# A fused encoder layer on eight cores: another order of the first weight units

## The edit

The first half of the memory keys (eight wide units) becomes units 0 to 7 with no own unit among them; behind them come four own units, then the second half among the rest of the cq jobs, then the values with gate jobs shifted by one, so that eight own units move from the first section to behind av. The memory tokens are loaded around units 0 to 6, x_own before unit 7 instead of before unit 0, the memory caches and x at later units. The first `LEAD` units are split ahead of the loops. The memory norm now comes first and the own norm second, so the indices of their signals change places.

```diff
--- before.py
+++ after.py
@@ -58,8 +58,8 @@
 O_CQ = O_IK + 72
 O_G = O_CQ + 1024
 
-START = 2
-MEM_AT = (1, 3, 5, 8, 11)
+START = 4
+MEM_AT = (0, 1, 2, 4, 6)
 C_IK, C_IF, C_IW = 256, 320, 336
 AK_COLS = C_IW + IH
 
@@ -125,9 +125,9 @@
     k, v = ([Job(n, n, i, KT) for i in range(2)] for n in ("mem_k", "mem_v"))
     br = [[Job("own", f"br{b}", n, 8) for n in range(4)] for b in range(3)]
     ak, av = Job("ctx", "ak", 0, KT, AK_COLS), Job("ctx", "av", 0, KT, 256)
-    order = (mixed([*cq, g[8]], k, START) + mixed([g[9], *iq, *aq], v)
-             + mixed([*g[10:12], g[4]], [ak, av], 4)
-             + mixed([*g[5:8], *g[0:2], *mq, *g[2:4], *br[2], *mo], mk + mv)
+    order = ([k[0]] * k[0].length + mixed(cq, [k[1]], START) + mixed([g[8], *iq, *aq], v)
+             + mixed([*g[9:12]], [ak, av], 4)
+             + mixed([*g[4:8], *g[0:2], *mq, *g[2:4], *br[2], *mo], mk + mv)
              + mixed([*br[1], *br[0]], [])
              + mixed(own("out", 4) + own("up", 2 * FB) + own("down", 4, FF // P), []))
     for u, j in enumerate(order):
@@ -155,9 +155,8 @@
 
 
 OWN = [j for j in JOBS if j.kind == "own"]
-X_AT = tuple(job("mem_k", 0).last + n for n in (20, 28))
-CACHE_AT = job("mem_k", 1).units[2]
-FIRST_WIDE = job("mem_k", 0).first
+X_AT = tuple(job("mem_k", 0).last + n for n in (36, 44))
+CACHE_AT = job("mem_k", 1).last
 
 
 FLOATS = {u: j.tiles * j.cols for j in JOBS for u in j.units}
@@ -240,17 +239,17 @@
         return unit + len(groups) * gap
 
     k0 = job("mem_k", 0)
-    put(2, ("own_squares", 0))
-    put(5, ("sums", 0), ("rms", 0))
-    for n, u in enumerate(k0.units):
-        put(max(u - LEAD, 0), ("mem_split", 2 * n), ("mem_split", 2 * n + 1))
-    for n, t in enumerate(MEM_AT[1:]):
-        put(t + 3, ("mem_squares", n))
-    assert MEM_AT[-1] + 4 < k0.last
-    put(k0.last - 2, ("sums", 1), ("rms", 1))
-    put(k0.last + 3, ("sums", 2), ("rms", 2))
+    for n in range(LEAD, k0.length):
+        put(n - LEAD, ("mem_split", 2 * n), ("mem_split", 2 * n + 1))
+    for n, t in enumerate((0, 1, 3, 5)):
+        put(t, ("mem_squares", n))
+    put(k0.last - 2, ("own_gain", 0))
+    put(k0.last - 1, ("sums", 0), ("rms", 0))
+    put(k0.last + 1, ("own_squares", 0))
+    put(k0.last + 4, ("sums", 1), ("rms", 1))
+    put(k0.last + 7, ("sums", 2), ("rms", 2))
     for n in range(2):
-        put(job("mem_v", 0).first + 6 + 3 * n, ("mem_k_add", n))
+        put(job("mem_v", 0).first + 10 + 3 * n, ("mem_k_add", n))
     for n in range(4):
         put(X_AT[n // 2] + 2 + 4 * (n % 2), ("x_squares", n))
         put(X_AT[n // 2] + 4 + 4 * (n % 2), ("x_gain", n))
@@ -580,7 +579,7 @@
         def _(sp):
             sp.dma_start(gcols[:, :, :].rearrange("p g k -> p (g k)"), a["gain_cols"]).then_inc(s.gains_in, 16)
             for j in range(NU):
-                if j == 0:
+                if j == 7:
                     sp.dma_start(xo[:, :, :].rearrange("p k t -> p (k t)"), a["x_own"]).then_inc(s.x_in, 16)
                 if j in MEM_AT:
                     n = MEM_AT.index(j)
@@ -703,11 +702,11 @@
                 one = ones[:, 0:1]
                 if i == 0:
                     pe.wait_ge(s.consts_in, 16)
+                    pe.wait_ge(s.mem_sum, 1)
+                    last = mm(M[2][:, 0:NMEM], ones, memsq[:, :])
+                elif i == 1:
                     pe.wait_ge(s.own_squares, 1)
                     last = mm(M[0][0:HB, 0:1], sqd[:, :], one)
-                elif i == 1:
-                    pe.wait_ge(s.mem_sum, 1)
-                    last = mm(M[2][:, 0:NMEM], ones, memsq[:, :])
                 elif i == 2:
                     for t in range(2):
                         last = mm(M[1][:, t:t + 1], memsq[:, t * P:t * P + P], one)
@@ -985,7 +984,7 @@
                 act.copy(xhi[:, k, :], xr[:, k, :]).then_inc(s.xc_hi, 1)
 
             def rms(i):
-                v, n = ((v1, HB), (vr, P), (vm_, P), (vx, P), (v2, HB), (vf, P))[i]
+                v, n = ((vr, P), (v1, HB), (vm_, P), (vx, P), (v2, HB), (vf, P))[i]
                 act.wait_ge(s.var, i + 1)
                 act.activation(v[0:n, 1, :], v[0:n, 0, :], ACT.Sqrt).then_inc(s.root, 1)
 
@@ -1008,7 +1007,7 @@
                         ins = act.activation(out, in_, ACT.Copy, scale=SCALE[j.name])
                     else:
                         v = v2 if j.name == "up" else v1
-                        act.wait_ge(s.inv, 5 if j.name == "up" else 1)
+                        act.wait_ge(s.inv, 5 if j.name == "up" else 2)
                         ins = act.activation(out, in_, ACT.Identity, scale=v[0:m, 2, :])
                     ins.then_inc(s.evicted, 1)
                     return
@@ -1158,7 +1157,10 @@
 
             act.wait_ge(s.gains_in, 16)
             act.activation(sq_part[:, 0:KT], gcols[:, 1, :], ACT.Identity)
-            assert FIRST_WIDE >= LEAD
+            for u in range(LEAD):
+                mem_split(2 * u)
+                mem_split(2 * u + 1)
+                split(u)
             stages = {"c_back": c_back, "mem_split": mem_split, "mem_squares": mem_squares, "x_squares": x_squares, "x_split": x_split, "rms": rms, "root_table": root_table, "evict": evict, "take": take, "gate": gate,
                       "c_scores": c_scores, "c_turn": c_turn, "c_values": c_values, "gate_rows": gate_rows, "index_key": index_key,
                       "keys": keys, "index": index, "q_scores": q_scores, "q_turn": q_turn, "q_values": q_values, "own_rows": own_rows, "decay_exp": decay_exp,
@@ -1191,6 +1193,10 @@
                 dve.scalar_tensor_tensor(mlo[:, k, :], mem_raw[:, k, :], gcols[:, 1, k:k + 1], f32(mhi[:, k, :]),
                                          ALU.mult, ALU.subtract).then_inc(s.mem_lo, 1)
 
+            def own_gain(_):
+                dve.wait_ge(s.x_in, 16)
+                dve.tensor_tensor(xst[:, :, :], xo[:, :, :], over_tokens(gcols[:, 0, :], R), ALU.mult).then_inc(s.x_st, 1)
+
             def own_squares(_):
                 own_.did(dve.tensor_tensor(xsq[:, :, :], xo[:, :, :], xo[:, :, :], ALU.mult))
                 own_.settle()
@@ -1235,8 +1241,8 @@
 
             def rms(i):
 
-                v, n = ((v1, HB), (vr, P), (vm_, P), (vx, P), (v2, HB), (vf, P))[i]
-                total = (M[0][0:HB, 0:1], M[2][:, 0:NMEM], M[1][:, 0:2], M[1][:, 0:2], M[0][0:HB, 0:1], M[1][:, 0:RF])[i]
+                v, n = ((vr, P), (v1, HB), (vm_, P), (vx, P), (v2, HB), (vf, P))[i]
+                total = (M[2][:, 0:NMEM], M[0][0:HB, 0:1], M[1][:, 0:2], M[1][:, 0:2], M[0][0:HB, 0:1], M[1][:, 0:RF])[i]
                 dve.wait_ge(s.summed, i + 1)
                 dve.tensor_scalar(v[0:n, 0, :], total, 1.0 / D, EPS, ALU.mult, ALU.add).then_inc(s.var, 1)
                 dve.wait_ge(s.root, i + 1)
@@ -1529,9 +1535,11 @@
             for n in range(2):
                 dve.memset(G[n][0:ODD, :], 0.0).then_inc(s.x_st, 1)
             dve.wait_ge(s.gains_in, 16)
-            dve.wait_ge(s.x_in, 16)
-            dve.tensor_tensor(xst[:, :, :], xo[:, :, :], over_tokens(gcols[:, 0, :], R), ALU.mult).then_inc(s.x_st, 1)
-            stages = {"c_turn": c_turn, "mem_split": mem_split, "own_squares": own_squares, "mem_squares": mem_squares, "x_squares": x_squares, "x_gain": x_gain, "x_split": x_split, "rms": rms, "evict": evict, "mem_k_add": mem_k_add, "take": take,
+            for u in range(LEAD):
+                mem_split(2 * u)
+                mem_split(2 * u + 1)
+                split(u)
+            stages = {"c_turn": c_turn, "mem_split": mem_split, "own_gain": own_gain, "own_squares": own_squares, "mem_squares": mem_squares, "x_squares": x_squares, "x_gain": x_gain, "x_split": x_split, "rms": rms, "evict": evict, "mem_k_add": mem_k_add, "take": take,
                       "add": add, "conv": conv, "gate_value": gate_value,
                       "finish": finish, "c_scores": c_scores, "gate_scan": gate_scan, "index_key": index_key,
                       "index": index, "select": select, "q_scores": q_scores, "row_cols": row_cols,
```

## What the kernel has to compute

```python
xn = rmsnorm(x, g_mix)
(mq, mk, mv, mo, mi, mf, aq, ak, av, iq, ik, iw, cq, gt) = split_in(xn @ w_in)
mkv = rmsnorm(mem_prompt, g_mem) @ w_mem_kv          # 256 memory tokens, 2048 -> 1024 keys | 1024 values
branch_a = mlstm(mq, mk, mv, mi, mf) * sigmoid(mo)
branch_b = dsa_attention(aq, iq, iw, ak, av, ik)     # top-k chosen keys
branch_c = softmax(cq @ mem_k.T * 256**-0.5) @ mem_v
h = x + (sum_b sigmoid(gt_b) * (branch_b @ w_branch[b])) @ w_out
y = h + (silu(gate) * value) @ w_down                # gate, value: conv3(rmsnorm(h) @ w_up)
```

## Baseline

| | us |
|---|---|
| median of 3 runs (lowest to highest) | 974.36 (973.99 to 974.8) |
| the profiled execution | 975.15 |
| its span on the slowest core (all cores: 965.6 to 973.4) | 973.4 |
| PE busy | 794.8 (82%) |
| DVE busy | 264.2 (27%) |
| ACT busy | 216.5 (22%) |
| chain that ended last | DMA 57%, PE 37% |
| read from HBM | 315.69 MB, 326 GB/s over the span |

### Profiler output for the unedited kernel

The page is one execution under the profiler, slowest core; times in us unless marked ns, Lnnn a source line. Parts: engine busy times, 40 slices in busy tenths (PEclk is TensorE's granted clock), DMA queues, the critical chain, the costliest instruction groups (busy, mean ns, idle before and its releaser), DMA issues.

```text
span 973.4 us, 9770 instructions; the slowest of 8 cores (965.6 to 973.4 us)
## 1 busy us (share of the span) xinstructions
PE 794.8 (82%) x3876; PEld 367.0 (38%) x3876; DVE 264.2 (27%) x588; ACT 216.5 (22%) x396; POOL 31.2 (3%) x64
## 2 busy tenths in 40 slices
PE   3899999999999999999978777776767676666665
PEld 1667555566444555555323221222222222121111
DVE  1662552524266333232321121111111111000001
ACT  1541432445232232232100111111111111000000
POOL 1000001112000000001000000000000000000000
PEclk8999999999999999999999999999999999999999
DMA  8999999899999999999999999999999999999993
GB/s 257 324 340 338 337 333 339 269 312 319 325 343 341 339 339 341 335 335 340 339 339 338 315 338 341 339 344 334 343 342 337 340 339 340 333 336 345 340 328 121
DMA packets 47877, 318.15 MB, mean 327 GB/s; under 512 B 5824, under 2 KB 6287, under 8 KB 11480
## 3 DMA queue, kind: packets, MB, share of 16 engines
q1 hardware_dynamic: 46168, 312.12, 95.4%
q0 software_dynamic: 1664, 5.41, 1.7%
HBM read 315.69 MB, written 1.82 MB: 326 GB/s over the span
## 4 chain that ended last, share of the span: by engine, by line
DMA 57%; PE 37%; DVE 2%; SPq 2%; ACT 1%; issue 1%; DVEq 0%; ACTq 0%
DMA w_raw<-in_w_pairs 39%; PE bank L632 36%; DMA w_raw_more<-in_w_pairs 15%; DMA w_raw<-in_w 2%; PE bank L635 1%; SPq L596 1%; DVE w_lo L1181 1%; ACT w_hi L963 1%; SPq L601 0%; SPq L588 0%; DVE mem_row_rms L1243 0%; DVE score L1423 0%; DVE score L1411 0%; DVE top L1421 0%; DVE mem_kT L1271 0%
## 5 line engine op out<-in xcount | busy, mean ns | idle before, releaser
L632 PE MATMUL bank<-w_raw,x_own_gained 128*45 128x512 f32 x660 | 159.0, 609 | 10.4 <-DMA w_raw<-in_w 10.4
L632 PE MATMUL bank<-w_raw,h_gained 128*45 128x512 f32 x480 | 116.8, 607 | 52.3 <-DMA w_raw<-in_w_pairs 50.4
L1181 DVE TENSOR_TENSOR w_lo<-w_raw,w_hi 128x1024 fp32r<-128x1024 f32 (+1 forms) x75 | 88.6, 1187 | 167.2 <-ACT w_hi L963 166.1
L963 ACT CAST w_hi<-w_raw 128x1024 fp32r<-128x1024 f32 (+1 forms) x75 | 75.6, 1014 | 139.0 <-DMA w_raw<-in_w_pairs 102.9
L632 PE MATMUL bank<-w_raw,y_product 128*43 128x512 f32 x272 | 65.3, 600 | 34.4 <-DMA w_raw<-in_w_pairs 34.3
L1330 DVE SCALAR_TENSOR_TENSOR conv<-u,conv_cols,conv 128x43 f32<-128x43 f32 x88 | 17.3, 260 | 224.8 <-ACTq L1062 224.8
L632 PE MATMUL bank<-w_hi,x_hi 128*128 128x512 f32 (+2 forms) x192 | 74.0, 386 | 4.9 <-DVE w_lo L1181 4.7
L632 PEld LDWEIGHTS bank<-w_raw,h_gained 128*45 128x45 f32 x480 | 26.8, 121 | 129.4 <-DMA w_raw<-in_w_pairs 62.4
L632 PEld LDWEIGHTS bank<-w_raw,x_own_gained 128*45 128x45 f32 x660 | 36.4, 121 | 88.7 <-issue 69.0
L632 PE MATMUL bank<-w_hi,x_lo 128*128 128x512 f32 (+2 forms) x192 | 69.4, 361 | 0.0
L632 PE MATMUL bank<-w_lo,x_hi 128*128 128x512 f32 (+2 forms) x188 | 68.0, 362 | 0.0
(11 more groups left out here) (294 smaller groups left out, 842.3 us busy)
## 6 DMA issues: line engine op xcount, KB each, us to landing
w_raw<-in_w_pairs SPq DMA_DIRECT2D x232, 1024.0 KB, 19.6
w_raw_more<-in_w_pairs SPq DMA_DIRECT2D x26, 1024.0 KB, 23.2
w_raw_late<-in_w_pairs SPq DMA_DIRECT2D x22, 1024.0 KB, 18.1
w_raw<-in_w SPq DMA_DIRECT2D x20, 512.0 KB, 14.6
w_raw<-in_w SPq DMA_DIRECT2D x8, 344.0 KB, 9.7
x_raw<-in_xT SPq DMA_DIRECT2D x2, 1024.0 KB, 20.4
mem_raw<-in_memT SPq DMA_DIRECT2D x3, 512.0 KB, 18.8
cache_mem_kT<-in_cache_mem_kT POOLq DMA_DIRECT2D x1, 1024.0 KB, 11.2
```

The source lines that it names most:

```text
L632: return pe.matmul(out, lhsT, rhs, start=first, stop=last)
L963: act.copy(whi[:, n % NH, 0:FLOATS[u]], raw_of(u)).then_inc(s.w_hi, 1)
L1181: dve.tensor_tensor(lo_of(u), raw_of(u), f32(whi[:, n % NH, 0:FLOATS[u]]), ALU.subtract).then_inc(s.w_lo, 1)
```

## Measured

Slower: a run takes 0.98% more time than it did.

| | before | changed |
|---|---|---|
| median, us (lowest to highest, 4 runs each) | 974.17 (973.68 to 974.8) | 984.69 (984.04 to 985.26) |
| the profiled execution, us | 975.15 | 985.26 |
| its span on the slowest core | 973.4 | 983.5 |
| PE busy | 794.8 (82%) | 816.9 (83%) |
| DVE / ACT busy | 264.2 / 216.5 | 263.7 / 216.9 |

The ratio is 1.0098, interval [1.0079, 1.0116]: 1% slower, against a forecast of 0.5% faster. Four chips were used.

The account below looks back on a forecast made before the run. The weight stream was taken as the bound, with holes where full buffers wait for TensorE. Half of a lead of about 9 us was to reach them: 974.4 - 4.5 = 969.9 us, predicted 970 us, range 965 to 977.

Parts of the forecast that it names:

- Its one way to a slower kernel: Between 20 and 45 us eight lone key units run the stream dry; with the later stall, near 978 us; slower 0.19.
- TensorE's work moves forward: At the start: first key half begins at 11 to 12 us, memory values near 79 us instead of 100 us.
- The holes get smaller: At 180 to 190 and 200 to 220 us: stream holes of 3.6 and 1.4 us shrink as TensorE gets ahead.
- The size, 4.5 us: Half of TensorE's lead reaches the holes in the weight stream, taking 4.5 us off the kernel's time.
- a lead of 9 us: After the first section: 21 us earlier, less 12.4 us of stream for eight later own units, about 9 us ahead.

## Looking back

### Why the prediction was wrong

**The main cause.** The kernel got slower because the granted clock of TensorE fell to 0.81 of full speed on a pair of cores, from about 46 to 206 us, in most executions of the changed kernel. At 0.81 the 160 us hold 30 us less TensorE work. In that part of the kernel the weight stream waits for TensorE to free its 16 buffers: on core 7 the stream fell to 274 and 222 GB/s between 140 and 180 us, where it had 343 and 323 before. Over the first 260 us that core took in 302 GB/s instead of 323, which at 339 GB/s is 16.1 us of transfer, of the 17.4 us by which its span grew (966.1 to 983.5). The other six cores kept full clock, and in the median they got shorter. On the third of the four chips used, executions of the changed kernel with such a pair took 983.95 us in the median (7 of 10) and those without 973.8 us (3 of 10), beside 974.8 us for the kernel before.

**Which part of the change sets it off.** The first half of the memory keys alone in front, with what goes along with it. On the third chip, with that half mixed with own units again and the later order kept, 0 of 10 executions had a low pair, against 7 of 10 for the full change. On the second chip, with the later order put back and the half left alone, 4 of 5 had one. On the third chip again, moving the memory norm's steps from behind unit 6 to behind unit 9, with the half still alone, gave 0 of 10 and 973.17 us, 0.18% less than before. So there the lone half is needed and isn't enough; the timing of stops and restarts behind it matters too. Whether the stop near 33 us (2.6 and 3.5 us on cores 6 and 7) does harm, or a later pause of 5.6 us at 42 us helps, is not settled: a kernel with neither had a low pair in 3 of 8, on a chip where the kernel before was not free of low pairs either, and the one traced event there began at 175 us.

**Why cores 6 and 7.** They are the sample group, and their memory tokens are zeros. In the changed kernel on the third chip they were low in 7 of 10 executions and the three pairs with real memory tokens never (0 of 30). With zeros on all cores, same chip, 7 of 12 pairs were low in three executions, 5 of them outside cores 6 and 7. With real tokens on cores 6 and 7, on the second chip, that pair was low in 0 of 7, but cores 0 and 1 once. So zero memory tokens make the low clock much likelier on a pair, and are not needed for it. Why they do is open.

**The step that failed.** The prediction took every TensorE duration from rows with a granted clock of 1.00 and carried them over to a denser schedule. It put the cost of a lower clock at nothing and never asked whether eight cores would be granted full clock; the runs showed 0.81 for 160 us and some 10 us on the kernel's time. Its one way to a slower kernel, a stream that runs dry between 20 and 45 us while the first key half holds its buffers, didn't happen: the low core 7 took in 328 GB/s there, and core 4 338, where it had 318 before.

**TensorE's work moves forward: right in direction, some 4 us short.** The forecast put the end of the second key half at 79 us instead of 100. On core 4, at full clock, its last eviction began at 83.3 us instead of 100.5; on the low core 7, at 89.0 instead of 98.8. The forecast's parts (a start at 11 to 12 us, 50 us of key units, 14 us of own units) add up to about 76 us, not 79. They hold no stop, and core 4 stopped for 3.2 us near 33 us and then ran at the half clock (0.50 from 36 to 41 us), which costs another 2.5 us.

**The holes get smaller: true for the core that the forecast read, less so for the rest.** The forecast took its hole of 3.6 us from core 4, which had carried 216 GB/s between 180 and 190 us. The same core carried 288 in the changed kernel. But the eight cores of the kernel before ranged from 214 to 361 GB/s in that stretch, and the six at full clock now from 278 to 307. Over the first 260 us the stream rose from 320 GB/s (mean of the eight cores) to 324 (mean of the six), which is some 3 us of transfer.

**The size, 4.5 us.** The forecast let half of a lead of 9 us reach the holes, which was a guess. On the first chip it looks right: a median span of 966.95 us over the six cores of the four runs, beside 971.65 over the cores of the profiled execution of before. But the time is that of the slowest of eight cores. On the third chip, executions of the changed kernel without a low pair gained 1.0 us (973.8 against 974.8, three executions), and the kernel with the norm steps moved gained 1.7 us. Part of the reason may be that the later order alone lengthens the median span, from 968.9 to 970.15 us, while the executions of the changed kernel without a low pair stand at 967.35. So even without the low clock the term was too large by more than half.

**How a reader could have seen the risk.** The forecast read the clock column as 1.00 and took it for a constant. The Trainium skill, page "TensorE: Matmul & The Clock Gate", section "Seeing it yourself", describes a peak-current limiter that takes the clock to 13/16 (81.2%), a third state beside 1.2 and 2.4 GHz, once three cores of a die run dense matmuls. The measured 0.81 agrees. The page has it take the whole die; here cores 4 and 5 of the same die stayed at 0.990 and 0.992 while 6 and 7 were low, and the measurement decides. The page also says that all-zero operands don't trip it. Here zeros for the memory tokens on all cores, with own units on real numbers behind them, gave two or three low pairs in 3 of 3 executions, on the chip where pairs with real tokens had none.

### What to carry to other kernels

Read the clock and the span of every core first: when the kernel is slower and its undisturbed cores are no longer than before, the new order of work has done no harm by itself, and the slowest core's trace alone shows only "more matmul time". Before packing dense wide work into the same microseconds on all cores, reckon with a clock of 0.81 for some 160 us on a pair, and look whether buffers depend on TensorE's pace there. Ask which cores get zeros as data, since here those were hit most. Judge such a change by many executions and by the count of low pairs: here moving a norm's steps by three units took them from 7 of 10 to 0 of 10.

### What the runs showed of the hardware

- A granted clock of 0.81 that starts within some 1 us on both cores of a pair (seen on 0 and 1, 2 and 3, 4 and 5, 6 and 7) and lasts about 160 us: from 44 to 47 us until about 206 us, and in another kernel from 175 to 333 us. It ended while TensorE was still fully busy.
- Which pair is hit changes with the data and from execution to execution: 6 and 7, with zero memory tokens, in all four runs on the first chip and in 7 of 10 on the third, 0 and 1 in a run with real tokens on the second, and several pairs at once when all had zeros.
- It is not the half clock after a stop: one core stood at 1.00 from 34 to 44 us and was at 0.81 from 46 us on; others had the half clock (0.50 for some 5 us) and no 0.81.
